# The rows of one partition of the whole weight stream laid end to end in HBM

**Profiler page.** The page is one execution under the profiler, slowest core; times in us unless marked ns, Lnnn a source line. Parts: engine busy times, 40 slices in busy tenths (PEclk is TensorE's granted clock), DMA queues, the critical chain, the costliest instruction groups (busy, mean ns, idle before and its releaser), DMA issues.

```text
span 251.4 us, 3790 instructions; the slowest of 8 cores (249.0 to 251.4 us)
## 1 busy us (share of the span) xinstructions
PE 222.1 (88%) x1688; PEld 174.9 (70%) x1688; DVE 36.6 (15%) x98; ACT 20.5 (8%) x43; POOL 5.8 (2%) x15
## 2 busy tenths in 40 slices
PE   0059999999999999999999999997999999975673
PEld 0049999999999999899999949752333334544441
DVE  0020210011111100312111202422011111100002
ACT  2110000000000000100000121211011111000002
POOL 1000100000010000000000002000000000000000
PEclk9999999999999999999999999999999999999998
DMA  6999999999999999999999999999999999999971
GB/s 142 272 366 339 329 343 338 348 339 322 320 350 339 335 339 348 335 338 332 347 342 348 331 339 339 325 347 345 340 339 349 336 334 348 340 345 325 326 271 43
DMA packets 12548, 81.27 MB, mean 323 GB/s; under 512 B 1522, under 2 KB 1778, under 8 KB 3060
## 3 DMA queue, kind: packets, MB, share of 16 engines
q1 hardware_dynamic: 11956, 80.41, 94.7%
q10 hardware_dynamic: 576, 0.62, 1.0%
HBM read 80.77 MB, written 0.26 MB: 322 GB/s over the span
## 4 chain that ended last, share of the span: by engine, by line
PE 65%; issue 26%; DMA 6%; DVE 1%; ACTq 0%; POOLq 0%; POOL 0%; ACT 0%
PE ps L299 32%; PE ps L312 16%; PE ps L322 7%; DMA x_win<-in_x 6%; PE ps L404 3%; PE ps L387 3%; PE ps L277 1%; PE ps L378 1%; PE ps L448 0%; PE ps L417 0%; DVE xm L539 0%; DVE x_own L683 0%; PE ps L452 0%; PE ps L425 0%; POOLq L74 0%
## 5 line engine op out<-in xcount | busy, mean ns | idle before, releaser
L299 PE MATMUL ps<-xm,w_raw 128*128 128x128 f32 x704 | 83.0, 282 | 15.7 <-DVE xm L548 15.7
L299 PEld LDWEIGHTS ps<-xm,w_raw 128*128 128x128 f32 x704 | 82.2, 198 | 15.9 <-issue 14.1
L322 PE MATMUL ps<-w_raw,xm 128*64 128x512 f32 (+1 forms) x224 | 42.8, 534 | 0.8 <-DVE xm L539 0.8
L312 PE MATMUL ps<-hidden,w_raw 128*128 128x128 f32 x352 | 41.1, 277 | 0.0
L312 PEld LDWEIGHTS ps<-hidden,w_raw 128*128 128x128 f32 x352 | 39.9, 192 | 0.8 <-issue 0.8
L322 PEld LDWEIGHTS ps<-w_raw,xm 128*64 128x64 f32 x224 | 15.4, 137 | 23.4 <-issue 20.0
L322 PE MATMUL ps<-w_raw,hidden 128*64 128x256 f32 x176 | 21.5, 385 | 8.0 <-DMA w_raw<-in_stream 8.0
L322 PEld LDWEIGHTS ps<-w_raw,hidden 128*64 128x64 f32 x176 | 13.2, 136 | 15.7 <-issue 11.4
L539 DVE TENSOR_TENSOR gated<-ps,r_wide 128x256 f32<-128x256 f32 x11 | 4.7, 424 | 57.9 <-PE ps L299 57.8
L501 ACT ACTIVATE gated<-gated 128x256 f32<-128x256 f32 x11 | 4.6, 416 | 78.8 <-DVE gated L539 78.8
L545 DVE SCALAR_TENSOR_TENSOR h_own<-ps,half_r,gated 64x512 f32<-64x512 f32 (+1 forms) x6 | 4.3, 711 | 27.2 <-ACT gated L524 27.2
(11 more groups left out here) (71 smaller groups left out, 63.0 us busy)
## 6 DMA issues: line engine op xcount, KB each, us to landing
w_raw<-in_stream SPq DMA_DIRECT2D x74, 1024.0 KB, 9.4
w_raw<-in_stream SPq DMA_DIRECT2D x2, 512.0 KB, 8.4
w_raw<-in_stream SPq DMA_DIRECT2D x4, 256.0 KB, 7.7
x_win<-in_x ACTq DMA_DIRECT2D x2, 256.0 KB, 12.8
w_pool<-in_pool SPq DMA_DIRECT2D x1, 256.0 KB, 9.8
w_spatial<-in_spatial SPq DMA_DIRECT2D x1, 256.0 KB, 9.8
out_own<-x_gained SPq DMA_DIRECT2D x1, 176.0 KB, 1.9
out_own<-x_gained ACTq DMA_DIRECT2D x1, 80.0 KB, 2.0
```

The lines of the kernel that those rows point to most:

```text
L299: last = nc.tensor.matmul(ps[:, GU_BANK[g % 2], cut], block_of(n, KD * side + k), xm[:, k, :], start=k == 0, stop=k == KD - 1)
L312: last = nc.tensor.matmul(ps[:, DOWN_BANK[j % 2], 0:P], block_of(n, i % BLOCKS), hidden[:, b, :], start=b == 0, stop=b == FB - 1)
L322: made = nc.tensor.matmul(ps[rows, bank, 0:width], stat, span(n, lo + e * apart, width), start=first, stop=last)
```

**Old kernel.**

| What | Value |
|---|---|
| Time, median of 3 runs | 253.27 us (253.04 to 254.19) |
| The profiled execution's own time | 253.12 us |
| Its span on the slowest core | 251.4 us |
| Spans of the 8 cores | 249.0 to 251.4 us |
| TensorE busy | 222.1 us (88%) |
| VectorE, ScalarE, GpSimd busy | 36.6, 20.5, 5.8 us |
| Granted TensorE clock, by core | 0.983 to 0.997 |
| Read from HBM | 80.77 MB |
| Weight queue, share of 16 DMA engines | 94.7% |
| Packets of the weight queue | 11,956 |

**Reference program.**

```python
def rmsnorm(x, g):
    return x * lax.rsqrt(jnp.mean(x * x, axis=-1, keepdims=True) + EPS) * g

def swiglu(h, w_gate, w_up, w_down):
    return (jax.nn.silu(h @ w_gate) * (h @ w_up)) @ w_down

x = x + 0.5 * swiglu(rmsnorm(x, ffn1_norm), ffn1_w_gate, ffn1_w_up, ffn1_w_down)
p = rmsnorm(x, mix_norm) @ w_in              # u_a | v_a | z_b, 512 columns each
y_a = gmlp_mixer(u_a, v_a, ...)              # gelu, per-head norm, causal 128x128 mix
y_b = pool_mixer(z_b, pool_w, pool_scale)    # causal means of 2, 4, 8, 16 positions
x = x + jnp.concatenate([y_a, y_b], axis=-1) @ w_out
x = x + 0.5 * swiglu(rmsnorm(x, ffn2_norm), ffn2_w_gate, ffn2_w_up, ffn2_w_down)
return rmsnorm(x, final_norm)
```

**Patch.** The stream is no longer an array of grains, each with its 128 rows, but an array of 128 rows, each with the 8 KB of all 76 grains behind one another and 4 KB of padding at its end: a pitch of 626,688 bytes (612 KB). A load of a grain takes 8 KB from each of the 128 rows. The pieces of the last two grains are no longer packed: each takes its 4 KB or 2 KB from each row. The number, size and order of the loads, their places in SBUF, their waits and all work of the engines are as before.

```diff
-PITCH = GRAIN + P
...
+PITCH = N_GRAINS * GRAIN + 8 * P
...
-        def packed(n):
-
-            flat = stream[n].rearrange("p c -> (p c)")[0:P * GRAIN]
-            return flat.rearrange("(i p c) -> i p c", i=PIECED[n], p=P)
+        def columns_of(n, lo, width):
+            return stream[:, n * GRAIN + lo:n * GRAIN + lo + width]
...
                 if n not in PIECED:
-                    sp.dma_start(w_raw[:, n % RING, :], stream[n, :, 0:GRAIN]).then_inc(w_loaded[n % RING], 16)
+                    sp.dma_start(w_raw[:, n % RING, :], columns_of(n, 0, GRAIN)).then_inc(w_loaded[n % RING], 16)
                     return
                 width = GRAIN // PIECED[n]
                 for i in range(PIECED[n]):
-                    sp.dma_start(w_raw[:, n % RING, i * width:(i + 1) * width], packed(n)[i]).then_inc(
+                    sp.dma_start(w_raw[:, n % RING, i * width:(i + 1) * width], columns_of(n, i * width, width)).then_inc(
                         piece_loaded[n, i], 16)
...
-    padded = np.zeros((N_GRAINS, P, PITCH), np.float32)
-    stream = padded[:, :, 0:GRAIN]
+    padded = np.zeros((P, PITCH), np.float32)
+    stream = padded[:, 0:N_GRAINS * GRAIN].reshape(P, N_GRAINS, GRAIN).transpose(1, 0, 2)
...
-        if n in PIECED:
-            padded[n].reshape(-1)[0:P * GRAIN] = stream[n].reshape(P, PIECED[n], -1).transpose(1, 0, 2).reshape(-1)
```

**After the run.** New time over old: 1.0057, so slower.

The kernel with the change takes 254.89 us, median of 7 runs (254.70 to 255.52), against 253.27 us (253.04 to 254.19). The ratio is 1.0057 with a 95% interval of 1.0039 to 1.0074: slower by 0.57%, or 1.6 us by the two medians. In some executions the cores of one die are granted a lower clock and the time is some per cent longer; these are left out of all ratios.

The account below looks back on a forecast made before the run. The prediction took the weight stream to bound the kernel: 253.3 us before, plus 1.9 us for a slower stream and 0.2 us for the unpacked last pieces, gave 255.4 us, with a range of 250.5 to 268.

Parts of the forecast that it names:

- the prediction's own rival: Weight stream: the 8.5 KB pitch makes DMA engines collide, the long pitch spreads rows; 345 GB/s, about 249.3 us; faster 0.22.
- The stream bounds the kernel: Whole kernel: the end lies where the last grain lands plus a fixed tail; each per cent of rate about 2.4 us.
- A loss of 0.8% of the rate, 1.9 us: Weight stream: scattered rows lower the rate from 339 to 336 GB/s, adding 1.9 us.
- The unpacked last pieces, 0.2 us: Last two grains: pieces of 2 KB per row, no longer packed, may add 0.2 us.
- The flat rate as a ceiling of the memory path: Weight stream: a flat 337 to 341 GB/s looks like the memory path's ceiling, leaving little room for a faster stream.
- Distance as the reason: Loads in HBM: neighbouring rows 612 KB apart, 128 spots of an 80 MB array; the scatter costs about 0.8% of rate.

**Why the prediction was right, and what was open in it.**

It forecast 255.4 us, in a range of 250.5 to 268, with a chance of 0.45 for slower by over 0.5%; the kernel took 254.89 us, 1.6 us or 0.57% more than before, so it lies only just in that class. The range was wide, and its lower end left out the 249.3 us of the prediction's own rival.

**The main cause.** The weight stream runs 0.8% slower. Both traces have the same 11,956 packets and 80.41 MB in the weight queue, and 222.1 us of work on TensorE. Between 20 and 230 us a core moves 70.60 MB after and 71.15 MB before, means of the 8 cores, and no core of after reaches the slowest of before. 0.55 MB at 336 GB/s are 1.6 us, the whole of the measured difference. On another chip the two kernels moved 70.75 and 71.29 MB, the same loss, and cores at a full clock took 251.9 and 250.2 us. What slows the stream is where the rows lie, as the only other part of the change, the unpacked last pieces, cost nothing that could be measured. By which property of the places, the distance or another, is not settled.

**The stream bounds the kernel: right.** It was read from SyncE's queue, which waits 73 times, 204.4 us in all, for an earlier load and about 1 us for buffers. The last 1 MB load is issued 1.8 us later after the change (231.3 for 229.5 us), and the first square of the final norm starts 1.7 us later. The whole delay of the stream reaches the end, though TensorE has its grains ahead of time until about 213 us. The slowest core's TensorE then waits 10.2 us for grains in place of 8.0 us. With a pitch of exactly 1 MB, at which the stream ran at 212 GB/s where a near layout on that chip had 319, the kernel took 386.8 us, 1.50 times as long.

**A loss of 0.8% of the rate, 1.9 us: right in sign and size.** The size was an estimate, taken as a fraction of the 3% by which stretches differ within one layout; no row had it. 0.77% was measured, on the first chip. How far stretches differ within one layout says nothing about another layout, so that the size came so close is luck. It also depends on the case: with 512 bytes in place of 4 KB of padding, also far, the stream moved 1.5% less than a near layout on a third chip, and the time was 1.0093 times that of before.

**The unpacked last pieces, 0.2 us: not seen.** The time from the first piece's issue to the first square of the final norm is 12.8 us before and 12.6 us after. The kernel before with this part of the change alone had a ratio of 1.0001 (0.9974 to 1.0028). No run shows such a cost; 0.2 us by itself is below what the interval, 0.7 us either way, can tell.

**The flat rate as a ceiling of the memory path: not exceeded.** The rival was that a long pitch spreads the rows better and lets the stream run at 345 GB/s. No layout that was run was faster than the kernel before; the best was one with a near pitch of 12.5 KB, at 0.9999 (0.9963 to 1.0035). That no layout at all can be faster is not shown. The Trainium skill puts a core's share of a shared HBM domain at about 358 GB/s, in "HBM Reference", section "Specifications (TRN2)"; the 338.8 GB/s of before (71.15 MB in 210 us) lie below it, and no run here reached it over a long stretch.

**Distance as the reason: supported, not shown.** The prediction named the scatter over an 80 MB array as the price. A pitch of 1 MB + 8.5 KB, which steps by the old 8.5 KB inside each megabyte, moved 70.73 MB where the change moved 70.75 and the kernel before 71.29 on the same chip: the old step does not help when the rows are far. A near pitch of 12.5 KB moved 71.13 MB. That supports distance. It is not the only thing that counts. A pitch of exactly 1 MB took 1.50 times as long, and one 8.5 KB longer lost only 0.8% of the stream. And a near pitch of 12 KB, on the third chip, moved 0.7% less than a near pitch of 8.5 KB, from one profile each, and took 259.87 and 261.16 us where the 16 executions of the kernel before that compare with them took 256.26 to 258.67. By distance alone it should have cost nothing. What inside the memory makes a far row dearer, no run shows. It stays open.

**What the times alone would have hidden.** On a second chip the ratio of the change was 1.0022 (0.9993 to 1.0050), though its stream lost the same 0.54 MB. There a profile of the kernel before has a core whose TensorE was granted 0.81 of its full clock from 182 us on, was busy for all of the time from there to 235 us, and ended at 253.4 us, while a core at a clock of 0.992 ended at 249.4 us. On such a core TensorE sets the end, and the layout does not matter: cores with a mean clock of 0.93 to 0.95 took 253.3 us before and 253.4 us after. In executions without such a core the medians were 253.25 us before and 254.55 us after.

**What to carry to other kernels.**

Where a queue waits for its own loads and hardly ever for buffers, a kernel is worth what its stream's rate is worth, and the layout in HBM belongs to it: lay what one load takes in one dense block, which no other layout here beat, and if rows must be far apart, keep their pitch off 1 MB (it took 1.50 times the time; 612 KB and 1 MB + 8.5 KB lost 0.8% of the stream). To find a change of under 1% in a stream, compare the bytes that every core moves in one long stretch, not short stretches: 8 cores over 210 us told 0.77% apart where one core over 16 us showed the opposite sign. And before a ratio of 1.00 is read as no effect, compare the cores at a full clock by themselves.

**What the runs showed of the hardware.**

- With unchanged packets of 8 KB and a DMA queue busy for about 95% of the span, the rate was 212 GB/s at a row pitch of 1 MB and 319 GB/s at 8.5 KB on the same chip. The busy share of a queue does not show how fast its packets are served.
- 8.5 KB added to the 1 MB pitch brought the ratio from 1.50 (on one chip) to 1.0023 (on another), but not the last 0.8% of the stream.
- The same kernel differs between chips by more than the change does: 253.3, 255.1 and 257.3 us for the kernel before.
- A granted clock of 0.81 on cores 0 and 1 from 182 us on did not slow their streams (340 and 336 GB/s from 182 to 200 us, 341 and 339 from 219 to 235 us), only TensorE: the layout's cost and the clock's cost are separate limits, and the later one sets the time.
